# Output projection interleaved with the last head's attention steps, conv branch closed per token group, memory rows prepared earlier

## The diff under test

The output projection becomes filling: a new generator `project` puts tile t into the list as soon as the last head's transposed output of its group of four tiles is there (`turned_to`) and the conv part of that group is closed. Conv is closed per token group: loads of the raw rows and the gain step are planned after each group's sum, with 4 buffers in place of 12, and the concatenated rows of a group are reloaded after that group's last conv projection. The norm, the transposes and the loads and stores of rows are items of the list. The budgets per step change from 0.95, 2.2, 2.2 to 1.5, 1.75, 1.75 in phases 1 to 3. The first memory transposes come ahead of the value tiles, all eight first memory query tiles are planned in phase 0, and up to 8 memory steps in place of 4 may follow a group of attention steps. The normed rows get four buffers.

```diff
-RATE = (1.65, 0.95, 2.2, 2.2)
+RATE = (1.65, 1.5, 1.75, 1.75)
...
                         if j == 3:
                             self.later(1.0, lambda: self.put("cr", tg))
+                            for i in range(4):
+                                self.later(1.1, lambda i=i: self.put("cl", 4 * tg + i))
+                                self.later(6.0 + 0.9 * i, lambda i=i: self.put("cf", 4 * tg + i))
+                            if tg == 3:
+                                self.later(1.2, lambda: self.put("rl", 0))
+                                self.later(10.0, lambda: self.put("rl", 1))
 
                     self.later(0.4, summed)
 
                 self.later(0.2, moved)
-
-    def conv_fin(self):
-        while ("cr", 3) not in self.put_at:
+                if j == 3 and part == 2:
+                    self.later(0.5, lambda tg=tg: self.put("mixl", tg))
+
+
+    def project(self, t):
+        tg = t // 4
+        while self.turned_to <= tg or ("cf", 4 * tg + 3) not in self.put_at:
             yield None
-        for n in range(12):
-            self.later(0.1 * n, lambda n=n: self.put("cl", n))
-        for n in range(16):
-            self.later(6.0 + 1.5 * n, lambda n=n: self.put("cf", n))
-            if n < 4:
-                self.later(6.2 + 1.5 * n, lambda n=n: self.put("cl", n + 12))
+        while ("rl", 0) not in self.put_at:
+            yield None
+        groups = (0, 1, 2, 3) if t < NT - 1 else (0, 2, 3, 1)
+        for n, cg in enumerate(groups):
+            b, was = self.take()
+            for k0 in range(0, 16, 4):
+                self.pe(4 * T512, "op", t, cg, k0, b, was)
+                yield 4 * T512
+
+            def added(n=n, cg=cg, b=b):
+                self.put("ob", t, cg, b)
+                self.give(b, "ob", (t, cg))
+                if n == 3:
+                    self.later(0.9, lambda: self.put("on", t))
+                    if t < NT - 1:
+                        for g in range(2):
+                            self.later(6.6 + 0.2 * g, lambda g=g: turned(g), True)
+
+            def turned(g):
+                b, was = self.take()
+                self.pe(8 * T128, "fT", t, g, b, was)
+
+                def copied():
+                    self.put("fTc", t, g, b)
+                    self.give(b, "fTc", (t, g))
+
+                self.later(0.3, copied)
+
+            self.later(max(0.2, self.put_at["rl", 0] + 6.5 - self.now), added)
...
     def fill(self):
         w = self.weights
         for t in range(3):
             yield from self.head(16 + t, 3)
+        yield from self.mem_rows(0)
         for t in range(3):
             yield from self.values(16 + t, 2)
-        p = [self.tile(1, t, 3, 2) for t in range(16)]
-        yield from self.mem_rows(0)
-        for t in range(3, 6):
-            yield from p[t]
+        p = [self.tile(1, t, 3, 2) for t in range(3, 16)]
+        yield from p.pop(0)
         yield from self.mem_rows(1)
-        yield from p[6]
+        yield from p.pop(0)
         yield from self.mem_k()
-        for t in range(7, 10):
-            yield from p[t]
+        for t in range(2):
+            yield from p.pop(0)
         yield from self.mem_v()
-        for t in range(10, 13):
-            yield from p[t]
-        for i in range(4):
+        for t in range(2):
+            yield from p.pop(0)
+        for i in range(8):
             yield from self.head(64 + i, 0)
-            if i < 3:
-                yield from p[13 + i]
-        w(1.0, 12, 3, 16, ("qkp", 31))
-        w(1.0, 13, 4, 16, ("qkp", 31))
-        w(1.0, 14, 2, 16, ("vp", 31))
-        for i in range(4):
-            yield from self.head(68 + i, 0)
-        while ("s", 1) not in self.put_at:
-            yield None
-        p = [self.tile(2, t, 3, 2) for t in range(16)]
+            if i > 3:
+                yield from p.pop(0)
+        while p:
+            yield from p.pop(0)
+        w(0.5, 12, 3, 16, ("qkp", 31))
+        w(0.5, 13, 4, 16, ("qkp", 31))
+        w(0.5, 14, 2, 16, ("vp", 31))
         for tg in (2, 3):
             for i in range(4):
                 while self.units < 8 * (tg - 1):
-                    if p:
+                    if p and ("s", 1) in self.put_at:
                         yield from p.pop(0)
                     else:
                         yield None
                 yield from self.head(64 + 4 * tg + i, 0)
-                if p:
+                if tg == 3:
                     yield from p.pop(0)
+            if tg == 2:
+                p = [self.tile(2, t, 3, 2) for t in range(16)]
         w(1.0, 0, 0, 16, ("qkp", 79))
         w(1.0, 4, 1, 16, ("qkp", 79))
         for t in p:
@@ -398,9 +430,8 @@
         yield from self.conv(3, 4, 0)
         w(1.0, 27, 4, 8, ("cp", (3, 3, 1)))
         w(1.0, 31, 0, 8, ("cp", (3, 3, 2)))
-        yield from self.conv_fin()
-        for tg in range(4):
-            self.later(2.0 + 8.0 * tg, lambda tg=tg: self.put("mixl", tg))
+        for t in range(NT):
+            yield from self.project(t)
 
 
     def stream(self):
@@ -409,7 +440,7 @@
                 for g in range(8):
                     for s in range(g + 1):
                         yield "a", hp, hh, g, s
-                    for _ in range(4):
+                    for _ in range(8):
                         if self.unit_ready():
...
+                if h == 7:
+                    self.turned_to = gp + 1
...
+        self.put("ended")
+        self.kept = ()
+        for b, was in ((0, ("p", j - 1)), (1, ("p", j - 1)), (4, ("acc", j - 1)), (5, ("acc", j - 1))):
+            self.freed[b] = was
+            self.free.append(b)
         while self.waiting or not done:
             if not done:
                 c = next(self.filling, 0)
                 done = c == 0
             if self.waiting and (done or c is None):
                 self.force()
+        self.ends = [[(b, self.freed[b]) for b in range(4 * i, 4 * i + 4)] for i in range(2)]
...
-        rawb = [arena_t[:, cb_ + 512 * i:cb_ + 512 * i + 512] for i in range(4)] + [arena_t[:, cb_ + 2112 + 512 * i:cb_ + 2112 + 512 * i + 512] for i in range(8)]
+        rawb = [arena_t[:, km_base + 512 * i:km_base + 512 * i + 512] for i in range(4)]
-        xb2 = [arena_t[:, scr_base:scr_base + 2048], arena_t[:, att_base - 512:att_base + 1536]]
+        xb2 = [arena_t[:, o:o + 2048] for o in (cb_, km_base, scr_base, att_base - 512)]
+
+        def normed(t):
+            return xb2[(0 if t < 8 else 2) + t % 2]
...
-            pe.wait_ge(*of("acc", NST - 1))
-            pe.wait_ge(*of("yc", (7, 3)))
-            pe.wait_ge(*of("ssq", (3, 3)))
-            pe.wait_ge(*of("p", NST - 1))
-            for q, (what, t, cg) in enumerate(wo_seq):
-                if q >= 8:
-                    pe.wait_ge(*of("wob", q - 8))
-                if what == "a":
-                    if t == 0:
-                        a_, b_ = WO_T[cg]
-                        pe.wait_ge(*of("wo%d" % a_))
-                        pe.wait_ge(*of("wo%d" % b_))
-                    if t % 4 == 0 and cg == 0:
-                        pe.wait_ge(*of("mx0_%d" % (t // 4)))
-                        pe.wait_ge(*of("mx1_%d" % (t // 4)))
-                        pe.wait_ge(*of("cf", t + 3))
-                    wa, wb = WO[24 + cg], WO[28 + cg]
-                    for c in range(16):
+                elif kind == "op":
+                    t, cg, k0, bk, was = a
+                    if k0 == 0:
+                        if t == 0:
+                            pe.wait_ge(*of("wo%d" % (24 + cg)))
+                            pe.wait_ge(*of("wo%d" % (28 + cg)))
+                        if t % 4 == 0 and cg == 0:
+                            pe.wait_ge(*of("mx0_%d" % (t // 4)))
+                            pe.wait_ge(*of("mx1_%d" % (t // 4)))
+                            pe.wait_ge(*of("cf", t + 3))
+                            pe.wait_ge(*of("yc", (6, t // 4)))
+                            pe.wait_ge(*of("yc", (7, t // 4)))
+                        pe.wait_ge(*of(*was))
+                    w = WO[24 + cg if k0 < 8 else 28 + cg]
+                    for c in range(k0, k0 + 4):
                         lhs = mix3[:, c - 10, tsl(t)] if c in (10, 11) else mixT[:, c, tsl(t)]
-                        ins = pe.matmul(bank(q % 8), lhsT=lhs, rhs=(wa if c < 8 else wb)[:, c % 8, :], start=(c == 0), stop=(c == 15))
-                    ins.then_inc(*up("wop", (t, cg)))
-                else:
+                        ins = pe.matmul(bank(bk), lhsT=lhs, rhs=w[:, c % 8, :], start=(c == 0), stop=(c == 15))
+                    if k0 == 12:
+                        ins.then_inc(*up("op", (t, cg)))
+                elif kind == "fT":
+                    t, g, bk, was = a
                     pe.wait_ge(*of("xb2", t))
-                    turn(xb2[t % 2], q % 8, 8, 1024 * cg).then_inc(*up("fT", (t, cg)))
+                    pe.wait_ge(*of(*was))
+                    turn(normed(t), bk, 8, 1024 * g).then_inc(*up("fT", (t, g)))
+
 
```

(169 more changed lines are left out.)

33 lines of the change are left out of this document (9 added, 24 removed).

## The computation

```python
h = rmsnorm(x, g_mix)
u, c_gate, b_gate, q, k, v, q_m = split(h @ w_in)        # 3x512 conv, 3x1024 diff attention, 512 memory queries
y_conv = rmsnorm(b_gate * causal_conv3(c_gate * u), g_conv_out)              # 512 channels
y_diff = diff_attention(q, k, v, ...)        # 8 heads: softmax(q1 k1) - lam * softmax(q2 k2), causal, per-head rmsnorm
y_mem  = rmsnorm(softmax(q_m k_m) v_m, g_mem_out)                            # 4 heads over 256 memory rows
x = x + concat(y_conv, y_diff, y_mem) @ w_o              # the output projection
x = x + (silu(hf @ w_gate) * (hf @ w_up)) @ w_down       # hf = rmsnorm(x, g_ffn), hidden 5632
```

## Baseline

| | us |
|---|---|
| median of 3 runs | 2973.63 |
| lowest of the runs | 2973.55 |
| the profiled execution's own time | 2972.63 |
| its span, slowest core (core 4) | 2971.1 |
| spans of the 8 cores | 2963.1 to 2971.1 |

### Profiler output for the unedited kernel

The page is one execution under the profiler, slowest core; times in us unless marked ns, Lnnn a source line. Parts: engine busy times, 40 slices in busy tenths (PEclk is TensorE's granted clock), DMA queues, the critical chain, the costliest instruction groups (busy, mean ns, idle before and its releaser), DMA issues.

```text
span 2971.1 us, 46497 instructions; the slowest of 8 cores (2963.1 to 2971.1 us)
## 1 busy us (share of the span) xinstructions
PE 2833.7 (95%) x16564; PEld 1395.7 (47%) x16564; DVE 1434.2 (48%) x2604; ACT 699.2 (24%) x1207; POOL 266.0 (9%) x482
## 2 busy tenths in 40 slices
PE   4999998899999799999999999999999999999999
PEld 2656555545544344444444444444444444444444
DVE  4854556455454434376666663200366666650000
ACT  3555565544434411111111110000011111110000
POOL 2421111101100011100000000000000000000000
PEclk9999999999999699999999999999999999999999
DMA  6433200311241654534444446666544444445665
GB/s 180 128 76 65 47 14 12 61 39 23 49 82 24 149 167 149 180 90 88 88 86 85 86 85 151 152 130 131 107 88 88 88 87 87 85 88 109 130 130 126
DMA packets 84846, 284.78 MB, mean 96 GB/s; under 512 B 23696, under 2 KB 38032, under 8 KB 57744
## 3 DMA queue, kind: packets, MB, share of 16 engines
q0 software_dynamic: 24192, 171.98, 32.7%
q1 hardware_dynamic: 60432, 109.83, 11.3%
HBM read 408.66 MB, written 45.09 MB: 153 GB/s over the span
## 4 chain that ended last, share of the span: by engine, by line
PE 86%; DVE 5%; issue 3%; ACT 3%; DMA 2%; POOL 0%; DVEq 0%; ACTq 0%; SPq 0%; POOLq 0%
PE ps L1006 35%; PE ps L1027 20%; PE ps L950 7%; PE ps L793 6%; PE ps L885 5%; PE ps L869 4%; PE ps L840 3%; PE ps L804 2%; PE ps L763 2%; DVE arena L1288 1%; ACT arena L1046 1%; DMA arena<-pos 1%; ACT arena L1086 1%; DMA arena<-wmix 1%; DVE arena L1429 0%
## 5 line engine op out<-in xcount | busy, mean ns | idle before, releaser
L1006 PE MATMUL ps<-arena 128*128 128x512 bf16 x4928 | 1072.8, 379 | 11.4 <-ACT arena L1177 4.8
L1006 PEld LDWEIGHTS ps<-arena 128*128 128x128 bf16 x4928 | 479.6, 98 | 603.9 <-issue 34.5
L1027 PE MATMUL ps<-arena 128*128 128x512 bf16 x2816 | 608.1, 379 | 0.0
L1429 DVE TENSOR_TENSOR arena<-arena,ps 128x512 f32<-128x512 f32 x528 | 362.1, 686 | 347.8 <-PE ps L1006 315.8
L1027 PEld LDWEIGHTS ps<-arena 128*128 128x128 bf16 x2816 | 275.5, 98 | 332.2
L1429 DVE TENSOR_TENSOR arena<-arena 128x1024 bf16<-128x1024 bf16 (+2 forms) x538 | 361.6, 719 | 69.8 <-DMA arena<-wgu 65.1
L1086 ACT ACTIVATE arena<-ps 128x1024 bf16<-128x1024 f32 (+1 forms) x288 | 280.9, 975 | 332.7 <-PE ps L840 330.4
L1429 DVE TENSOR_TENSOR arena<-ps,arena 128x512 bf16<-128x512 f32 (+1 forms) x152 | 104.3, 686 | 485.7 <-PE ps L1027 483.7
L793 PE MATMUL ps<-arena 128*128 128x512 bf16 x1280 | 312.0, 383 | 0.9 <-DMA arena<-wmix 0.9
L1177 ACT ACTIVATE arena<-ps 128x512 f32<-128x512 f32 x88 | 52.2, 593 | 803.3 <-PE ps L1006 803.3
L950 PE MATMUL ps<-arena 128*128 128x512 bf16 x1024 | 225.5, 381 | 1.7 <-DVE arena L1417 1.7
(11 more groups left out here) (115 smaller groups left out, 1519.7 us busy)
## 6 DMA issues: line engine op xcount, KB each, us to landing
arena<-wgu POOLq DMA_DIRECT2D x88, 1024.0 KB, 7.9
arena<-wd POOLq DMA_DIRECT2D x40, 1024.0 KB, 11.0
arena<-x SPq DMA_DIRECT2D x32, 1024.0 KB, 5.9
arena<-wmix POOLq DMA_DIRECT2D x32, 1024.0 KB, 14.6
run<-arena SPq DMA_DIRECT2D x16, 1024.0 KB, 4.2
arena<-run SPq DMA_DIRECT2D x64, 256.0 KB, 12.3
out<-arena SPq DMA_DIRECT2D x64, 256.0 KB, 17.0
mix<-arena SPq DMA_DIRECT2D x40, 128.0 KB, 1.8
```

Source lines behind the costliest of these rows:

```text
L1006: ins = pe.matmul(bank(b0 + bk), lhsT=lhs[:, kc, :], rhs=rhs[:, kc, :], start=(first and kc == 0), stop=(last and kc == 7), skip_group_che ...
L1027: ins = pe.matmul(bank(i), lhsT=places[ch][:, tsl(i)], rhs=w[:, c, :], start=(ch == 0), stop=(ch == NHC - 1))
L1429: dve.tensor_tensor(out=dst, in0=a, in1=b, op=op).then_inc(*up(name, key))
```

## On the chip

Run time went down by 1.6%.

The changed kernel takes 2925.95 us in the median (lowest 2920.56). Against the kernel before the ratio is 0.9842, 95% interval 0.9818 to 0.9866, which is 47 us of 2975. The profiled execution spans 2925.8 us on its slowest core, core 0, against 2971.1 us before; the other cores span 2912.0 to 2918.5 us. In some executions all or part of one die runs at a lower granted clock from early on; ratios and times leave out the executions that it slowed most, and where it may still weigh, the median core's span is given as well.

A forecast was written before the change was run, and what follows sets the result against it. TensorE was taken to bound the kernel, the gain being idle time and low clock in gaps less new waits: 33 + 12 + 8 - 11 = 42 us, so 2973.6 - 42 = 2932 us, range 2906 to 2960.

The forecast's parts named there:

- The end of attention gives 33 us back: End of attention, to 1038 us: projection tiles needing only early outputs of head 7 fill 35 us lost, about 33 return.
- The gap near 600 us gives 12 us back: Near 600 us: 17 us lost to tiles waiting for weights; phase 1's larger budget asks earlier, conv covers, 12 us return.
- The thin filling of phase 1 gives 8 us back: Rest of phase 1: 23.3 us idle in 200 falls to 9 at the preceding stretch's 5% share, 8 us return.
- Smaller budgets in phases 2 and 3 cost 4 us: Phases 2 and 3: smaller budgets expose the latency of the exponentials more, an estimated loss of 4 us.
- Square, additions and late loads cost 7 us: ScalarE Square and VectorE additions precede exponentials and masks; first projections may wait for last weights or rows: 7 us lost.
- the way in which I saw the forecast fail: In-order engines: late weights, rows or conv loads stop attention; three waits of 15 to 20 us plus clock give 2985 us.

## Afterwards

### Why the prediction held, and which of its steps did not

The main cause of the measured outcome: before the change TensorE was idle or ran at a low clock where the planner had no filling left or the filling waited, and the changed kernel fills those places. Between 250 and 1300 us the lost time (idle, plus busy time times the missing clock) fell by 45.6 us, and the span by 45.3. Three parts share it. The last column is the median span of all cores in the executions counted, and how far it lies below that of the kernel before, measured beside it (2968.4 us for the first two rows, 2966.8 for the next two, 2965.9 for the last):

| kernel | ratio to before | us of 2975 | median core, us |
|---|---|---|---|
| order of the filling with the memory part alone | 0.9971 (0.9958 to 0.9984) | -9 | 2959.3, -9 |
| conv closed per group and projection inside the last steps alone | 0.9915 (0.9886 to 0.9944) | -25 | 2944.0, -24 |
| both, budgets of before | 0.9891 (0.9854 to 0.9929) | -32 | 2932.1, -35 |
| everything except the projection inside the steps | 0.9892 (0.9865 to 0.9919) | -32 | 2935.4, -31 |
| everything | 0.9842 (0.9818 to 0.9866) | -47 | 2916.2, -50 |

The parts are worth about as much together as singly, 9 + 25 against 32, and the budgets add 15 on top of the two. The intervals of the last three rows touch, so the 15 us rest on the median core as well, where they are 16. The projection is the largest single part, but most of the gain is there without it.

By stretches the forecast was 12 + 8 = 20 us back from the middle of attention, 4 us lost by the smaller budgets, and 33 - 7 = 26 back at the end, 42 in all. The trace of the slowest cores gives 24.2, a gain of 1.8 in place of the loss, and 19.6 at the end and behind it, 45.6 in all. So the total fits in part because errors of opposite sign cancelled.

Point by point, against 2932 us forecast and 2925.95 measured:

- *The end of attention gives 33 us back.* Right on seven of eight cores, too large on the core that sets the time. From 950 to 1050 us its lost time fell from 41.6 to 22.6 us, by 19; the other seven cores of the execution lose 6.7 to 10.2 us there, where they lost 37.2 to 42.5. In the experiments the projection's place was worth 25 us alone and 15 us as the last part added, 19 on the median core. The difference on the slowest core is a new wait (below).
- *The gap near 600 us gives 12 us back: tiles wait there for weights, and the larger budget of phase 1 asks for them earlier while conv work covers the load.* The size was right, 13.4 us from 550 to 650 us, and conv work does cover the load; the cause was wrong. TensorE waited only 0.9 us for weights there before: the steps had no filling (they were bare) because conv projections may enter the list only after the memory branch, which ended at step 167 of 320, and the next tiles only at step 176. The changed kernel at the budgets of before still loses only 2.1 us in the stretch, and the kernel before with nothing but the new order of the filling 2.8. It is that order which closes the gap: the memory branch ends at step 124, so conv projections begin at step 148 in place of 180, and the plan's 10 bare steps there fall to none or one.
- *The thin filling of phase 1 gives 8 us back.* From 250 to 550 us 10.8 us came back, again by the order of the filling: idle time there is 23.7 us before, 18.4 after, 16.4 with the changed kernel at its old budgets and 15.7 with only the order changed.
- *Smaller budgets in phases 2 and 3 cost 4 us.* This step failed. The idle time from 650 to 950 us rose by 1.0 us (9.3 to 10.4), so the latency of the exponentials hardly showed; and with all the old budgets the changed kernel is 15 us slower. There TensorE reaches a conv projection before its weights: they were among five blocks of 1024 KB asked for from 830 us on, landed after 29.89 us, and TensorE waited 13.2 us. In the changed kernel such blocks are asked for from 817 us on and TensorE waits for none. Whether the smaller budgets of phases 2 and 3 or the larger one of phase 1 did that was not separated.
- *Square, additions and late loads cost 7 us.* These were not measured one by one; on seven cores they fit into the 6.7 to 10.2 us lost at the end. On the slowest core one wait did more: the conv gain step on VectorE waited for raw rows stored and loaded back, a mask stood behind it, and TensorE waited 9.0 us; the window from 960 to 980 us then ran at clock 0.50, 14.70 x 0.50 = 7.4 us more. That is the way in which I saw the forecast fail, once instead of three times. In one execution with the reloads of the concatenated rows planned 5.5 us later the longest such wait on that core was 2.6 us, but the kernel's time did not change measurably.

A rival reading, that slower pacing of phases 2 and 3 alone would spread conv over the bare steps and need no projection there, fell: with only the budgets of phases 2 and 3 lowered in the kernel before, it became 19 us slower (ratio 1.0064, 1.0039 to 1.0089). The bare steps had hidden the closing of conv and the reload of the concatenated rows; without them TensorE stood 34.1 us at the first projection.

Two pages of the Trainium skill bear on this. On core 0 TensorE was granted 0.50 of its clock from 960 to 980 us, behind a window with 13.44 of 20 us busy, and 0.96 in the window after. The Trainium skill's page "TensorE: Matmul & The Clock Gate", section "What you observe", shows matmuls in a row first issued at about half the rate of the later ones; this trace agrees as to the two levels. 128 KB raw stores issued behind 1280 KB of reloads on the same queue took 4.3 to 7.0 us to land over the eight cores and 1.7 to 4.6 us when issued ahead of them. The Trainium skill's page "DMA: Bandwidth & Descriptors", section "Queues, rings and completion order", says that each DMA engine takes the descriptors of one ring in order; these times agree with it.

What stays open: the share of the memory rows' place against that of the eight early query tiles and of the 8 memory steps per group, which were changed together; the new budget of phase 1 against those of phases 2 and 3; and the fourth raw store, 7.5 to 10.9 us with the reloads later and 9.6 to 13.5 before. The 9.0 us wait was seen on one core of one execution. The closing of conv by group was not run without the projection under the old budgets.

### What to carry to other kernels

Before costing filling work that moves into a gap, look at what the gap hides: bare steps may cover loads and closing work, and pacing alone then turns idle steps into one long wait. A wait in one engine's ordered list stops every engine that needs a later item of it, so give small round trips through memory more time in the plan, and put them ahead of large reloads on the same queue. When steps are bare, look in the list for what bars the filling: here it was the end of another branch, and moving that branch earlier closed the gap. And a faster pace of filling is only a gain while its weights arrive in time: check when the loads are asked for and when they land, not just the budget of work.

### What the runs showed of the hardware that was not expected

The same program lost its clock on one core and not on another at the same place: core 1, with 16.75 and 16.74 of 20 us busy, kept a granted clock of 1.00 from 940 to 980 us, while core 0, with 13.44 us busy from 940 to 960 and a single wait of 9.0 us, ran the next 20 us at 0.50, that is 1.2 in place of 2.4 GHz. So a wait of 9 us cost 7.4 us more by the clock. Core 6 of the same execution, 17.48 us busy from 960 to 980 us, ran at 0.83. A weight load of 1024 KB from these blocks has a median of 14.7 us to landing over the changed kernel, yet took 27.9 us as one of five issued close together, and 29.89 us in the same kernel with the old budgets. A 128 KB load of raw rows, which landed within 4.2 us on seven cores, took 9.06 us on the core where it was issued together with a 1024 KB weight load, and a 128 KB store took up to 13.5 us behind other transfers, where stores of the same size elsewhere in the kernel have a median of 1.9 us.
